# Decoder step of mLSTM, retention and gated-DeltaNet heads: heads of different kind take turns, weight splitting moves ahead of mixer work in odd slots

## What was changed

After quad `first`, a gated-DeltaNet head and a head of another kind alternate: gated-DeltaNet 0, retention 0, gated-DeltaNet 1, and so on, four pairs with retention, then three with mLSTM; the eighth gated-DeltaNet head is followed by the last mLSTM head in the output quad, as that one was before. The front of a gated-DeltaNet head thereby runs in a retention or mLSTM quad, and no longer in the quad of another gated-DeltaNet head (that of head 0 stays in `first`). Weight loads, parameter and state loads and stores follow the new order, the output projection waits for its chunks by the turn of their heads, and the semaphore of the gated output is split by kind. In odd slots `hi_part` (but in the last slot of a unit) and `lo_part` are issued ahead of the mixer step; in the quad with the last head they stay behind it. The work is otherwise the same.

```diff
-                def gdn_pair(i, last):
-                    for par in range(2):
-                        h = 2 * i + par
-                        after = None if last and par else (n0 + h + 1, l * H_C + h + 1, h + 1, 1 - par, p0 + i + par)
-                        quad(q0 + 1 + h, "gdn", l, (n0 + h, l * H_C + h, h, par, p0 + i), after)
-
-                with eng.Fori(0, H_C // 2 - 1) as i:
-                    gdn_pair(i, False)
-                gdn_pair(H_C // 2 - 1, True)
-                with eng.Fori(0, H_B // 2) as i:
-                    for par in range(2):
-                        h = 2 * i + par
-                        quad(q0 + 1 + H_C + h, "ret", l, (n0 + H_C + h, l * H_B + h, h, par, p0 + H_C // 2 + i))
-                for h in range(H_A - 1):
-                    quad(q0 + 1 + H_C + H_B + h, "mls", l, (n0 + H_C + H_B + h, l * H_A + h, h, h % 2, p0 + (H_C + H_B + h) // 2))
-                h = H_A - 1
-                last_head = (n0 + H_C + H_B + h, l * H_A + h, h, h % 2, p0 + (H_C + H_B + h) // 2)
+                def pair(i, other, k):
+
+                    g0 = l * H_C
+                    quad(q0 + 1 + 2 * i, "gdn", l, (n0 + 2 * i, g0 + i, i, 0, p0 + i))
+                    quad(q0 + 2 + 2 * i, other, l, (n0 + 2 * i + 1, l * H_B + k, k, 1, p0 + i),
+                         (n0 + 2 * i + 2, g0 + i + 1, i + 1, 0, p0 + i + 1))
+
+                with eng.Fori(0, H_B) as i:
+                    pair(i, "ret", i)
+                for i in range(H_B, H_C - 1):
+                    pair(i, "mls", i - H_B)
+                i = H_C - 1
+                quad(q0 + 1 + 2 * i, "gdn", l, (n0 + 2 * i, l * H_C + i, i, 0, p0 + i))
+                last_head = (n0 + 2 * i + 1, l * H_A + H_A - 1, H_A - 1, 1, p0 + i)
                 quad(q0 + HEADS, "out", l, (0, 0), last_head=last_head)
...
 
+        def turn_of(k):
+
+            return 2 * k if k < H_C else 2 * (k - H_C) + 1
...
-            with sp.Fori(0, DEPTH * QUADS) as Q:
+            def next_units(Q, unit, after):
                 for s in range(4):
                     for c in range(4):
 
                         sp.wait_ge(sem("lo_ready"), 16 * Q + 4 * s + c + 1)
-                        load(c, 4 * Q + s + 1)
+                        load(c, unit + s + 1 if s < 3 else after)
+
+            with sp.Fori(0, DEPTH) as l:
+                q0, u0 = l * QUADS, l * (4 * QUADS)
+
+                with sp.Fori(0, H_C - 1) as i:
+                    next_units(q0 + 2 * i, u0 + 4 * i, u0 + 4 * (H_C + i))
+                    next_units(q0 + 2 * i + 1, u0 + 4 * (H_C + i), u0 + 4 * (i + 1))
+                i = H_C - 1
+                next_units(q0 + 2 * i, u0 + 4 * i, u0 + 4 * (H_C + i))
+                next_units(q0 + 2 * i + 1, u0 + 4 * (H_C + i), u0 + 4 * HEADS)
+                with sp.Fori(HEADS, QUADS) as q:
+                    next_units(q0 + q, u0 + 4 * q, u0 + 4 * (q + 1))
...
-                with pool.Fori(0, (H_C + H_B) // 2) as i:
-                    for par in range(2):
-                        head(l, n0 + 2 * i + par, p0 + i, par, True)
-                for h in range(H_A):
-                    head(l, a0 + h, p0 + (H_C + H_B) // 2 + h // 2, h % 2, h < H_A - 1)
+                with pool.Fori(0, H_C - 1) as i:
+                    head(n0 + 2 * i, n0 + i, n0 + H_C + i, p0 + i, 0)
+                    head(n0 + 2 * i + 1, n0 + H_C + i, n0 + i + 1, p0 + i, 1)
+                i = H_C - 1
+                head(n0 + 2 * i, n0 + i, n0 + H_C + i, p0 + i, 0)
+                head(n0 + 2 * i + 1, n0 + H_C + i, None, p0 + i, 1)
...
-                            pe.wait_ge(sem("ul_ready"), ul_before(l, kind, x[0]) + k + 1)
+                            pe.wait_ge(sem("ul_ready"), ul_before(l, kind, x[0]) + (turn_of(k) if kind == "out" else k) + 1)
...
+                    store_prompt_state(n, l * HEADS + (H_C + H_B if mls else H_C) + hk)
...
+                    store_prompt_state(n, l * HEADS + hk)
...
             def quad(Q, kind, l, x, front=None, last_head=None):
                 for t in range(SLOTS):
+                    s, c = divmod(t, 8)
+                    if t % 2 and c < 7 and not last_head:
+                        hi_part(Q, (t + 1) // 2 + 4)
                     mixer(t, kind, l, x)
                     if last_head:
                         mixer(t, "mls", l, last_head, last=True)
                     if front:
                         gdn_front(t, front)
-                    s, c = divmod(t, 8)
...
-                    if t % 2 and not (last_head and t == 13):
+                    if t % 2 and (c == 7 or last_head and t != 13):
                         if last_head and t == 15:
                             hi_part(Q, 11, joined)
                         hi_part(Q, (t + 1) // 2 + 4, joined)
...
-                    y = finish_rest(n, par, not mls)
+                    y = finish_rest(n, par, None if mls else kind)
                     if not mls:
-                        dve.wait_ge(sem("y_gated"), silu_count(l, kind, hk))
+                        dve.wait_ge(sem("ret_y_gated"), nk + 1)
...
             def quad(Q, kind, l, x, front=None, last_head=None):
                 for t in range(SLOTS):
+                    if t % 2 and not last_head:
+                        lo_part(Q, t // 2 + 4)
                     mixer(t, kind, l, x)
                     if last_head:
                         mixer(t, "mls", l, last_head, last=True)
                     if last_head and t == 15:
                         evac(Q, 0, kind, l, x)
-                    if t % 2:
-                        lo_part(Q, t // 2 + 4, l if last_head else None)
+                    if t % 2 and last_head:
+                        lo_part(Q, t // 2 + 4, l)
                     if front:
                         gdn_front(t, l, front)
                     if t % 8 == 7 and not (last_head and t == 7):
```

More of the change, by code:

```diff
@@ L382, in load_state, with head @@
                 pool.dma_start(SIN[:].rearrange("p b e -> p (b e)"), one("sin", n)).then_inc(sem("state_in"), 16)
-            def head(l, n, pair, par, next_head):
-                if next_head:
+            def head(n, at, next_at, pair, par):
+                if next_at is not None:
                     held("head_done", n + 1)
-                    load_parameters(n + 1, 1 - par)
-                    load_rows(n + 1, 1 - par)
-                if next_head:
+                    load_parameters(next_at, 1 - par)
+                    load_rows(next_at, 1 - par)
+                if next_at is not None:
                     held("state_decayed", n + 1)
                     held("state_read", n + 1)
-                    load_state(n + 1)
+                    load_state(next_at)
                 held("state_ready", n + 2)
-                pool.dma_start(one("sout", n)[:, HD:], CDEC.rearrange("p b e -> p (b e)")).then_inc(sem("state_out"), 16)
+                pool.dma_start(one("sout", at)[:, HD:], CDEC.rearrange("p b e -> p (b e)")).then_inc(sem("state_out"), 16)
                 held("state_out", 16 * (n + 1))
@@ L877, in gates, with store_prompt_state @@
                     fn(IR[:, SEQ:T], IR[:, SEQ:T], ACT.Exp).then_inc(gate("inter", 0)[0], 1)
-            def store_prompt_state(n):
+            def store_prompt_state(n, at):
                 act.wait_ge(sem("state_kept"), n + 1)
-                act.dma_start(d["sout"][bass.ds(n, 1), :, 0:HD].rearrange("a p e -> p (a e)"), SOUT[:]).then_inc(sem("prompt_out"), 16)
+                act.dma_start(d["sout"][bass.ds(at, 1), :, 0:HD].rearrange("a p e -> p (a e)"), SOUT[:]).then_inc(sem("prompt_out"), 16)
             def spread(out, a, name):
@@ L920, in head_scale, with linear_head @@
                 fn(GATE[:], LG[:], ACT.Exp, scale=-1.0).then_inc(sem("head_scale"), 1)
-            def linear_head(step, kind, x, last):
+            def linear_head(step, kind, l, x, last):
                 n, nk, hk, par, pair = x
@@ L962, in linear_head @@
                 if step == 5:
-                    store_prompt_state(n)
+                    store_prompt_state(n, l * HEADS + (H_C + H_B if mls else H_C) + hk)
                     act.wait_ge(sem(f"{kind}_head"), nk + 1)
@@ L1016, in gdn_front, with gdn_head @@
                                   CNEW[:].rearrange("p c w -> p (c w)")).then_inc(sem("cnew_out"), 16)
-            def gdn_head(t, x):
+            def gdn_head(t, l, x):
                 n, nk, hk, par, pair = x
@@ L1086, in mixer @@
                 if kind == "gdn":
-                    gdn_head(t, x)
+                    gdn_head(t, l, x)
                 elif kind in ("ret", "mls"):
@@ L1093, in mixer @@
                         if t == slot:
-                            linear_head(step, kind, x, last)
+                            linear_head(step, kind, l, x, last)
                 elif kind == "first":
@@ L1301, in finish_rest @@
                 if silu:
-                    tt(HHD[:], YY, Z[par][:, 3], ALU.mult).then_inc(sem("y_gated"), 1)
```

(7 more changed lines are left out.)

## The program it belongs to

```python
def _layer(x, pos, st, lp):
    h = _rmsnorm(x, lp['norm_mix_pre'])
    y, new_st = _token_mixers(h, pos, st, lp)
    x = x + _rmsnorm(y, lp['norm_mix_post'])
    h = _rmsnorm(x, lp['norm_mlp_pre'])
    u = jnp.square(jax.nn.relu(jnp.einsum('btd,df->btf', h, lp['w_up'])))
    x = x + _rmsnorm(jnp.einsum('btf,fd->btd', u, lp['w_down']), lp['norm_mlp_post'])
...
    proj = jnp.einsum('btd,de->bte', h, lp['w_in']).astype(f32)
...
    ya = jax.nn.sigmoid(oa) * _head_norm(ha, lp['norm_mlstm'], False)
...
    yb = jax.nn.silu(gb) * _head_norm(hb, lp['norm_ret'], True)
...
    conv = sum(xc[:, w:w + T] * cw[w] for w in range(CONV_W))
    q3, k3, v3 = jnp.split(jax.nn.silu(conv), 3, axis=-1)
    qg = _l2norm(heads(q3, H_C)) * HEAD_DIM ** -0.5
    kg = _l2norm(heads(k3, H_C))
...
    hc, Gs = _gated_delta(qg, kg, heads(v3, H_C), g, beta, G0.astype(f32))
    yc = jax.nn.silu(gcz) * _head_norm(hc, lp['norm_gdn'], False)
    y = jnp.concatenate([ya, yb, yc], axis=-1).astype(h.dtype)
    y = jnp.einsum('bte,ed->btd', y, lp['w_out'])
```

## Where the time went without the edit

| | value |
|---|---|
| median of three runs | 3278.93 us |
| profiled execution | 3280.49 us, span 3278.9 us |
| PE busy | 3122.5 us (95%) |
| VectorE (DVE) busy | 1930.1 us (59%) |
| ScalarE (ACT) busy | 1535.4 us (47%) |
| chain that ended last | PE 79%, DVE 9%, ACT 5%, issue 4%, DMA 2% |
| weight matmuls on PE (six costliest PE groups) | 19968 of 23264 |

### Profiler output for the unedited kernel

The page is one execution under the profiler, slowest core; times in us unless marked ns, Lnnn a source line. Parts: engine busy times, 40 slices in busy tenths (PEclk is TensorE's granted clock), DMA queues, the critical chain, the costliest instruction groups (busy, mean ns, idle before and its releaser), DMA issues.

```text
span 3278.9 us, 72394 instructions
## 1 busy us (share of the span) xinstructions
PE 3122.5 (95%) x23264; PEld 3057.9 (93%) x23264; DVE 1930.1 (59%) x3923; ACT 1535.4 (47%) x3564; POOL 84.5 (3%) x161
## 2 busy tenths in 40 slices
PE   5999999998999999999869999999989999999997
PEld 5989999998999999999869989999989999999997
DVE  5677755656545545455567777556665455454555
ACT  4566654544433334334446666545444333343333
POOL 0000000000000000000010000000000000000000
PEclk9999999999999999999989999999999999999999
DMA  3344455643544444544423444555435444444454
GB/s 132 128 133 135 132 162 161 185 155 110 175 166 159 164 164 166 166 160 164 151 84 121 131 132 137 168 167 177 155 118 167 165 164 167 162 163 164 163 167 147
DMA packets 266061, 499.24 MB, mean 152 GB/s; under 512 B 34272, under 2 KB 39552, under 8 KB 265664
## 3 DMA queue, kind: packets, MB, share of 16 engines
q1 hardware_dynamic: 243360, 443.56, 41.3%
q0 software_dynamic: 14496, 51.05, 4.7%
q10 hardware_dynamic: 8064, 2.80, 0.3%
HBM read 475.30 MB, written 22.01 MB: 152 GB/s over the span
## 4 chain that ended last, share of the span: by engine, by line
PE 79%; DVE 9%; ACT 5%; issue 4%; DMA 2%; DVEq 1%; ACTq 0%; SPq 0%; POOLq 0%; POOL 0%
PE PU L455 71%; PE PABCD L455 4%; PE PE_ L455 2%; ACT Y L787 2%; PE PF L455 2%; ACT AE L787 1%; DVE WL L1156 1%; DMA RAW<-in_w 1%; ACT WH L787 1%; DVE Y L1170 1%; PE PABCD L458 1%; DVE Y L1321 1%; DVE AE L1500 1%; DVE X L1173 0%; PE PE_ L458 0%
## 5 line engine op out<-in xcount | busy, mean ns | idle before, releaser
L455 PE MATMUL PU<-HH,WH 128*128 128x288 f32 x4096 | 1285.4, 314 | 59.3 <-DVE HL L1161 48.0
L787 ACT ACTIVATE WH<-RAW 128x512 fp32r<-128x512 f32 x1669 | 965.2, 621 | 591.9 <-PE PU L455 437.5
L455 PE MATMUL PU<-HL,WH 128*128 128x288 f32 x4096 | 1212.6, 296 | 0.0
L455 PE MATMUL PU<-HH,WL 128*128 128x288 f32 x4096 | 1208.7, 295 | 0.0
L1156 DVE TENSOR_TENSOR WL<-RAW,WH 128x512 fp32r<-128x512 f32 x1668 | 1074.5, 687 | 223.0 <-ACT WH L787 205.8
L455 PEld LDWEIGHTS PU<-HH,WH 128*128 128x128 f32 x4096 | 774.6, 189 | 79.2 <-DVE HL L1161 49.4
L455 PEld LDWEIGHTS PU<-HL,WH 128*128 128x128 f32 x4096 | 775.8, 189 | 7.0
L455 PEld LDWEIGHTS PU<-HH,WL 128*128 128x128 f32 x4096 | 775.0, 189 | 0.0
L455 PE MATMUL PU<-UH,WH 128*128 128x288 f32 x2560 | 759.0, 296 | 3.2 <-DVE UL L1310 2.0
L455 PE MATMUL PU<-UL,WH 128*128 128x288 f32 x2560 | 755.2, 295 | 0.0
L455 PE MATMUL PU<-UH,WL 128*128 128x288 f32 x2560 | 752.7, 294 | 0.0
(11 more groups left out here) (245 smaller groups left out, 2244.4 us busy)
## 6 DMA issues: line engine op xcount, KB each, us to landing
RAW<-in_w SPq DMA_DIRECT2D x1669, 256.0 KB, 3.7
SIN<-in_sin POOLq DMA_DIRECT2D x32, 512.0 KB, 4.2
out_sout<-Y POOLq DMA_DIRECT2D x32, 512.0 KB, 5.3
BC<-gate_rows POOLq DMA_DIRECT2D x32, 304.0 KB, 4.3
AUX<-in_aux POOLq DMA_DIRECT2D x32, 152.0 KB, 3.4
X<-in_x SPq DMA_DIRECT2D x4, 576.0 KB, 7.5
out_y<-X SPq DMA_DIRECT2D x4, 576.0 KB, 2.8
Y<-in_gw POOLq DMA_DIRECT2D x2, 1024.0 KB, 5.0
```

Source lines behind the costliest of these rows:

```text
L455: return nc.tensor.matmul(out, lhsT, rhs, start=start, stop=stop, skip_group_check=True)
L787: return nc.scalar.activation(out, in_, f, **kw)
```

## On the chip

The edit cost 0.54% of the run time.

The kernel after takes 3297.94 us (median of four runs, 3296.65 to 3298.51) against 3278.68 us before in the same comparison: ratio 1.0054, 95% interval 1.0042 to 1.0066. It is slower by 19.3 us between the medians, 17.7 us by the ratio, and the whole interval lies above 1.

The account below looks back on a forecast made before the run. TensorE was taken to bound the head quads, so only its idle time could move: 12 us gain against 16 us loss, net +4 us a layer, +8 us in all, giving 3287 us, range 3252 to 3313 us.

Parts of the forecast that it names:

- retention loss: Between slots 18 and 25 of four retention quads a layer, TensorE waits 1.3 us each for the front's chain.
- the weight order counted as nothing net: Weight work first in odd slots fills waits for TensorE but delays the mixer step behind it: nothing net.
- 12 of the 17.7 us of idle time: TensorE idles 17.7 us in the first layer's gated-DeltaNet quads; 12 us of it were counted as gone.
- The front's waits: Waits for the front's sums, 5.5 us in seven quads, were to leave the gated-DeltaNet quads.
- the root's wait: Wait for the root of the inverse in gated-DeltaNet quads, 7.7 us, was to go mostly.
- 3 us of waiting each: Loss in each of three mLSTM quads a layer, the front's chain having only bare slots between 18 and 25.
- nearly full there: VectorE work in retention and mLSTM quads rises to about 30 and 31 us in about 34.5 us of TensorE time.
- The estimate of 10 us for a front: VectorE work of one front: taps and products 7.3 us, with its smaller steps about 10 us.
- the tail of the last gated-DeltaNet head: Loss of 2 us a layer where this tail runs into the output quad.
- The way to the other side: In-order slack absorbs the front in lighter quads, 12 us a layer stay won, about 3255 us; chance of faster 0.36.

## Review

### Why the prediction was right, and where its steps failed

The forecast was slower, 3287 us with a range of 3252 to 3313 us; the time was 3297.94 us, 0.54% slower (0.42 to 0.66%). Direction and range held, the size was 8 us where 18 to 19 were lost, and two steps of the argument were wrong; a third thing, TensorE work that moves with the front, was left out. The direction owes something to luck: the sum held 24 us of gain in the gated-DeltaNet quads where 2.9 us came, and 8 us too much of loss in the retention quads. With the retention loss alone sized as measured the same sum would have said no change.

- **The main cause** is that the two halves of the change spoil each other. Heads taking turns, alone, kept the time nearly (+0.14%): they saved 20.7 us in the gated-DeltaNet quads and lost somewhat more elsewhere. Weight work ahead of the mixer, alone, changed nothing (-0.04%, interval -0.14 to +0.05%). Together they cost 0.54%, and 17.8 of the 20.7 us are lost again. With the weight work put behind the mixer again in slots 1 and 3 of the gated-DeltaNet quads only, 1.0054 became 1.0018.
- **The mechanism**: ScalarE's rounding of weights in slot 1 of the gated-DeltaNet quad stands ahead of the decay exponentials and waits for its load, which lands 6 us into the quad. The exponentials start 6.6 us into the quad, 5.9 us with the turns alone, 3.4 us before, and TensorE waits in slot 5 for the root, VectorE's first step (L1436 to L1442) of the matrix inverse, which needs them: 25.9 us over the run, against 13.4 us with the turns alone and 16.0 us before. Putting the work of slots 1 and 3 back brought this wait to 10.6 us and slot 5 from 2.87 to 1.80 us. That the rounding's place costs the time is thereby shown. Why its load is late is read from the trace and was not tried: the last taps of the front and the state addition (1.21 us) stand ahead of VectorE's subtraction of slot 27, and only its end frees the raw tile for the load.
- **Not all of it is this border.** Of the 17.8 us, 6.1 are in the first gated-DeltaNet quad of each layer, which follows quad `first`: its exponentials wait for the transfer of the gate rows and start 8.3 and 7.6 us into the quad, against 5.9 and 5.7 us with the turns alone, while quad `first` itself is 3.1 us shorter in both layers together. Why that transfer lands later was not tried. With weight work ahead of the mixer in the old order of heads these two quads grew too, by 3.7 us. Of the 11.7 us in the other fourteen quads, putting the weight work of slots 1 and 3 back gave back 9.4 us. TensorE's clock has a small part: in one of these fourteen it fell, and that quad took 45.3 us where the same quad of the first layer took 43.7 us.
- **Wrong step: the weight order counted as nothing net.** Weight work ahead of the mixer was taken as a fill for waits against a small delay. That is what it came to in the old order. In the new one it adds 0.40% (1.0054 against 1.0014), for in a chain that already crosses the border of two quads late it costs its length plus the wait for its load: 0.6 + 0.5 us in the gated-DeltaNet quad that begins at 478.3 us, and slot 5 fell by 1.07 us without it.
- **Wrong step: 12 of the 17.7 us of idle time in the gated-DeltaNet quads of a layer counted as gone.** The front's waits did go (5.5 to 1.5 us in the first layer), but the root's wait did not mostly go, it nearly doubled (7.7 to 14.0 us). Gained were 2.9 us in both layers, 1.5 us a layer. With the turns alone the gain would have been 10.4 us a layer, near the forecast, but not for its reason: the root's wait fell by only 2.6 us over the whole run, and about 7 of the 10.4 us, by the estimate in the next point, are TensorE work that left these quads with the front.
- **That work was left out of the account by quad.** A front has four matmuls for its sums of squares. Slots 20 and 21 of an mLSTM quad, where the first two now stand and nothing waits, take 2.07 us where they took 1.60 us, so a front takes TensorE about 1 us, an estimate from these slots. It cancels in the whole, but it makes the gated-DeltaNet quads shorter and the others longer without any wait. An mLSTM quad before and after:

```profile
608.20:641.40 33.20, 33.20 (x256) 32.44 (x255) 20.88 (x44) 16.90 (x40) 2.42 (x5) 1.00 0.59 177
442.30:478.30 36.00, 34.63 (x260) 33.22 (x259) 26.69 (x62) 22.45 (x60) 1.63 (x3) 1.00 0.42 143
```

(Length, then TensorE, its weight loads, VectorE and ScalarE busy.)

- **Right in number: the mLSTM quads.** 3 us of waiting each were forecast, 36.05 - 33.3 = 2.8 us each came, 16.6 us in six quads, the largest single item of the loss. By the estimate above 1.8 of the 2.8 us are waiting and 1.0 us is work. That the cause of the waiting is what VectorE does after slot 18 was shown by leaving out the 1.95 us reciprocal, with a 0.46 us operation in its place: 1.5 us less in every such quad, and 1.0031 in place of 1.0054.
- **Its reason was half wrong**: VectorE was said to be nearly full there, with about 31 us of work. It is busy for 26.7 of 36.0 us in this mLSTM quad. Over the quad it is not full; but from slot 18 on it works without a gap for 6.7 us (462.8 to 469.5 us), and there the reciprocal's time, ahead of the front's taps, reached TensorE. The estimate of 10 us for a front is the sum of its steps, which overlap in the records; a retention quad and the gated-DeltaNet quad ahead of it rose together by 7.4 us of busy time, from 24.8 + 19.6 = 44.4 us to 27.0 + 24.8 = 51.8 us:

```profile
320.50:364.40 43.90, 41.18 (x324) 39.56 (x323) 26.98 (x62) 24.89 (x69) 2.70 (x5) 1.00 0.45 150
364.40:398.30 33.90, 33.90 (x252) 32.65 (x251) 24.80 (x54) 21.93 (x58) 1.73 (x3) 1.00 0.45 147
```

The retention quad alone shows less than was moved into it, since late work slips past its end: 13 subtractions fall inside it, where a quad has 16, and 7 of the front's 9 taps.

- **Over-sized: the retention quads**, 1.3 us each forecast, 33.9 - 33.6 = 0.3 us each measured. The front's 1 us of matmuls came in and slot 8, where TensorE waits in these quads, fell from 2.98 to 2.25 us.
- **Right: the output quad.** 2 us were forecast for the tail of the last gated-DeltaNet head; its first slot lasts 2.85 us where it lasted 0.80 us. In the waits of that slot:

```profile
PE PU L469 <- DVEq L1329: 1.9, 1, 1.9
```

The way to the other side, that in-order slack absorbs the front at about 3255 us, did not come about; even with the turns alone the kernel was 0.14% slower.

### What to carry to other kernels

When work is moved to a lighter stretch, look at its last steps and not at the sum: a stretch with spare engine time but shorter main-engine time leaves less to hide a chain behind, and what ends late is paid at the border. TensorE work that moves along shortens one stretch and lengthens the other without any wait, and is to be counted before the waits are. Work with slack of its own, such as preparing weights, may stand ahead of a chain only where that chain has slack too, and above all where it does not itself wait for a transfer. Two rearrangements that are each neutral should be timed together and apart, and slot by slot, before either is kept or dropped.

### What the runs showed of the hardware

The reciprocal of 128x288 values took VectorE 1.95 us, against 0.46 us for a product or a maximum of the same shape, 4.2 times as long, and in the mLSTM quads the difference of 1.5 us passed to TensorE in full. The Trainium skill, "VectorE: DVE Perf Modes", section "First, the fixed hardware budget", says that this operation divides iteratively with a repeat count of 8; the trace agrees that it is much slower than a simple one, its factor here being 4.2.

The granted clock of TensorE fell to its lower level inside gated-DeltaNet quads in which TensorE had waited long for the root. With ScalarE's rounding of slot 29 alone put back, it did so in six of fourteen quads (0.50, which is 1.2 of 2.4 GHz, from 492.8 to 496.0 us in one), and such a quad took 45.3 us against 44.1 us. A wait can thus cost more than its own length; what decides it is open, as a slot 5 of 3.61 us also came without a fall (3.73 us in the one just named).

Two engines that hand work to each other kept the time only with both halves moved: with ScalarE's half of the weight work alone put back behind the mixer step the time rose to 1.0210 of the kernel before, with no work added. That is the largest effect of the study. Part of it is the clock: eleven of fourteen quads had a fall, at some 1.6 us each (47.3 against 45.7 us), by estimate 17 of the 46.7 us by which the gated-DeltaNet quads exceed those of the kernel after.
